# xo projection and MLP of the first block as one stage, w_up's products by one level of Strassen's scheme

### What does this kernel compute?

```python
o = jnp.einsum("bhsm,bmhd->bshd", probs, v).reshape(bsz, s, D_MODEL)
x = x + o @ w_xo                                     # 1024 x 1024
hm = rms_norm(x, norm_mlp[i])
x = x + jnp.square(jax.nn.relu(hm @ w_up[i])) @ w_down[i]   # 1024 x 4096, 4096 x 1024
```

### What does the change do?

`xo_mlp` replaces `add_product` for xo and `mlp`; one block in place of two, all of it written out without loops. `MlpStream` replaces `Weights` there.

- A weight is used in operations of [128, 4, 128], half of K. Five ring slots hold hi and lo of an operation (`RING`), three raw slots still take 512 KB (`RAW`). ACT rounds (`round`), POOL makes the rest (`rest`); both are 512 columns. Five operations are split in the attention stage by POOL.
- w_up in pairs: two raw units hold A11, A12 and A21, A22, the halves of K by two tiles of columns. POOL forms four sums of them (`sum_into`). The activation side is h's halves of K by the halves of positions: b11, b21, b22 and the differences t1 (in h's place), t2, t3, t4 in buffers behind the fixed tensors. Seven products P0 to P6 of 12 matmuls (4 rows of K x 3, one half of positions) replace 96 matmuls of two tiles. They accumulate in five PSUM banks A, B, C, D, E, some of which ACT (`seed_u`, `seed_last`) or DVE (`add_fifth`, `end_fifth`) has filled from another bank before.
- Eight groups of two pairs, each followed by the 8 tiles of w_down over 4 rows of K (24 matmuls a tile); banks 5 to 7 take w_down's halves in turn. DVE adds each half to x.
- The norm: column sums by PE of one column a tile (`pe_columns`), root's argument and reciprocal on DVE, spread by PE, kept by ACT; the factor's reciprocal is applied after the square: DVE takes max(p, 0) times it, then times max(p, 0) (`evict`).
- `late`'s squares go to two buffers of their own, and POOL splits w_in_2's first two tiles behind `used` of the last operations.
- The memory for DMA descriptors that the framework sets aside is 1024 in place of 16384.

```diff
-                            w_up.ready(pe, i, u)
-                            wait(pe, taken, (g * pairs + i) * 4 + (2 * u - 2))
-                            if not w_up.skip(i, u):
-                                w_up.multiply(pe, u, [c.ps[:, 2 * u], c.ps[:, 2 * u + 1]], c.h_hi, c.h_lo).then_inc(c.tile_done, 1)
...
+RAW, RING = 3, 5
+HK = KT // 2
+GROUPS = 8
...
+        if unit < KT:
+            return 2 * unit + 2
+        g, m = divmod(unit - KT, 8)
+        if m >= 4:
+            return self.down_pool(g, 2 * (m - 4) + 1) + 1
+        return self.pair_pool(g, m // 2) + (self.LO6 if m % 2 else self.SUM5)
...
+    def round(self, act, o):
+        if o >= self.total:
+            return
+        kind, unit, m, count = self.place(o)
+        wait(act, self.used, o - RING + 1)
+        at_unit, src = self.source(o)
+        if at_unit is None:
+            act.wait_ge(self.pooled, count + self.SUMS[m])
+        else:
+            self.wait_loaded(act, at_unit)
+        act.copy(self.hi(o)[:], src).then_inc(self.rounded, 1)
...
+    def rest(self, pool, o):
+        at_unit, src = self.source(o)
+        pool.wait_ge(self.rounded, o + 1)
+        pool.tensor_tensor(self.lo(o)[:], src, self.hi(o)[:].bitcast(F32), ALU.subtract).then_inc(self.pooled, 1)
+    def sum_into(self, pool, o, a, b, op, after):
+        wait(pool, self.used, o - RING + 1)
+        wait(pool, self.pooled, after)
+        pool.tensor_tensor(self.sum(o), a, b, op).then_inc(self.pooled, 1)
...
+        self.wait_loaded(pool, unit + 1)
+        self.sum_into(pool, o + 1, a21, a22, ALU.add, 0)
+        self.wait_loaded(pool, unit)
+        self.rest(pool, o)
+        self.sum_into(pool, o + 3, s1, a11, ALU.subtract, count + self.SUM1)
+        self.rest(pool, o + 1)
+        self.rest(pool, o + 2)
+        self.sum_into(pool, o + 4, a21, a11, ALU.subtract, 0)
+        self.sum_into(pool, o + 5, a12, s2, ALU.subtract, count + self.SUM3)
+        for m in (3, 4, 5, 6):
+            self.rest(pool, o + m)
...
+    def product(self, pe, o, out, hi, lo, start=True, stop=True, before=None):
+        pe.wait_ge(self.pooled, self.ready(o))
+        w_hi, w_lo = self.hi(o), self.lo(o)
+        for k in range(HK):
+            if before:
+                before(k)
+            for w, a in ((w_hi, hi), (w_hi, lo), (w_lo, hi)):
+                last = pe.matmul(out, w[:, k], a(k), start=start and k == 0 and w is w_hi and a is hi,
+                                 stop=stop and k == HK - 1 and w is w_lo, skip_group_check=True)
...
+            for unit in range(RAW, s.units):
+                s.fetch(sp, unit)
+            for u in range(2):
+                sp.wait_ge(s.pooled, s.released(s.units - RAW + u))
+                late.weights.fetch(sp, u, 0)
+        @block.gpsimd
+        def _(pool):
+            for o in range(RING, 2 * KT):
+                s.rest(pool, o)
+            for g in range(GROUPS):
+                for q in range(2):
+                    s.pool_pair(pool, g, q)
+                for n in range(KT):
+                    s.rest(pool, s.down_op(g, n))
+            for u in range(2):
+                pool.wait_ge(s.used, s.total - 2 + u)
+                late.weights.split_tile(pool, 0, u)
+            late.weights.ahead = 2
...
+                if p:
+                    pe.wait_ge(hid_ready, 4 * p - 3)
+                else:
+                    pe.wait_ge(added, KT - 1)
+                s.product(pe, o, ps[:, A], *b11, before=after_split(h_split, 0)).then_inc(s.used, 1)
+                wait(pe, hid_ready, 4 * p - 2)
+                s.product(pe, o + 1, ps[:, E], *t1, before=after_split(t_split, 0)).then_inc(s.used, 1)
+                pe.wait_ge(xcopied, 3 * p + 1)
+                s.product(pe, o + 2, ps[:, A], *b21, start=False, before=after_split(h_split, HK)).then_inc(s.used, 1)
+                s.product(pe, o + 3, ps[:, B], *t2_at, start=False, before=after_split(t_split, HK)).then_inc(s.used, 1)
+                if p == 0:
+                    norm.pe_columns(pe)
+                pe.wait_ge(xadded, 2 * p + 1)
+                s.product(pe, o + 4, ps[:, B], *t3_at, start=False, before=after_split(t_split, 2 * HK)).then_inc(s.used, 1)
+                if p == 0:
+                    norm.pe_spread(pe, 0)
+                s.product(pe, o + 5, ps[:, C], *b22, start=False).then_inc(s.used, 1)
+                if p == 0:
+                    norm.pe_spread(pe, 1)
+                pe.wait_ge(xcopied, 3 * p + 3)
+                s.product(pe, o + 6, ps[:, DD], *t4_at, start=False, before=after_split(t_split, 3 * HK)).then_inc(s.used, 1)
...
+                for k in range(HK):
+                    for place, h in enumerate(down_halves(0)):
+                        pe.wait_ge(hid_ready, done + (4, 4, 7 - h, 6 + 2 * (1 - h))[k] if k != 2 else done + (5, 7)[h])
+                        for w, a in ((w_hi, hid_hi), (w_hi, hid_lo), (w_lo, hid_hi)):
+                            last = pe.matmul(ps[:, bank_of(g, 0, place)], w[:, k], a[:, k, half[h]],
+                                             start=k == 0 and w is w_hi and a is hid_hi, stop=k == HK - 1 and w is w_lo)
...
+                act.wait_ge(added, k + 1)
+                if k < HK:
+                    act.activation(c.h_hi[:, k, half[0]], c.x[:, k, half[0]], ACT.Copy, scale=gain(k)).then_inc(h_rounded, 1)
+                    act.wait_ge(diffed, k + 1)
+                    act.activation(c.h_hi[:, k, half[1]], ps[:, 4 + k % 2], ACT.Copy, scale=gain(k)).then_inc(t_rounded, 1)
+                else:
+                    wait(act, t_split, k - 1 if k >= HK + 2 else 0)
+                    scaled(k, form_bank(k))
+                    act.activation(c.h_hi[:, k], c.x[:, k], ACT.Copy, scale=gain(k)).then_inc(h_rounded, 1)
+                    if k > HK:
+                        round_t2(k - HK - 1)
+                norm.square(act, k)
+            round_t2(HK - 1)
+            def seed_u(p):
+                act.wait_ge(s.used, s.pair_op(p // 2, p % 2) + 1)
+                wait(act, xadded, 2 * p)
+                act.copy(ps[:, B], ps[:, A]).then_inc(xcopied, 1)
...
+            o = s.pair_op(0, 0)
+            seed_u(0)
+            s.round(act, o + 4)
+            keep_fifth(0)
+            s.round(act, o + 5)
+            begin_third(0)
+            begin_third(1)
+            for k in range(HK):
+                round_third(k)
+                if k + 2 < HK:
+                    begin_third(k + 2)
+            s.round(act, o + 6)
+            begin_fourth(0)
+            begin_fourth(1)
+            round_fourth(0)
+            begin_fourth(2)
+            seed_last(0)
+            norm.act_keep(act, 0)
+            round_fourth(1)
+            begin_fourth(3)
+            s.round(act, o + 7)
+            round_fourth(2)
+            round_fourth(3)
+            norm.act_keep(act, 1)
+            s.round(act, o + 8)
+            round_hidden(0, 0, 0, 0, A)
+            s.round(act, o + 9)
+            round_hidden(0, 1, 1, 1, E)
+            round_hidden(0, 2, 0, 1, C)
+            s.round(act, o + 10)
+            round_hidden(0, 3, 1, 0, DD)
...
+                    seed_u(p)
+                    s.round(act, o + 4)
+                    keep_fifth(p)
+                    s.round(act, o + 5)
+                    s.round(act, o + 6)
+                    round_hidden(p, 0, 0, 0, A)
+                    s.round(act, o + 7)
+                    seed_last(p)
+                    s.round(act, o + 8)
+                    round_hidden(p, 1, 1, 1, E)
+                    s.round(act, o + 9)
+                    round_hidden(p, 2, 0, 1, C)
+                    s.round(act, o + 10)
+                    round_hidden(p, 3, 1, 0, DD)
...
+                dve.wait_ge(s.used, 2 * k + 2)
+                dve.tensor_tensor(c.x[:, k], c.x[:, k], ps[:, 2 * (k % 2):2 * (k % 2) + 2, :].rearrange("p b n -> p (b n)"),
+                                  ALU.add).then_inc(added, 1)
+                if k < HK:
+                    dve.wait_ge(added, k + 1)
+                    dve.tensor_tensor(ps[:, 4 + k % 2], c.x[:, k, half[1]], c.x[:, k, half[0]], ALU.subtract).then_inc(diffed, 1)
+                if k:
+                    split_b(k - 1)
+                    if k <= HK:
+                        split_t1(k - 1)
+                    else:
+                        form_t2(k - 1 - HK)
+                        if k > HK + 1:
+                            split_t(t2, 1, k - 2 - HK, 6 + k % 2)
+                if k > 1:
+                    norm.dve_add(dve, k - 1)
+            form_t2(HK - 1)
+            split_b(KT - 1)
+            split_t(t2, 1, HK - 2, 6)
+            split_t(t2, 1, HK - 1, 7)
+            norm.dve_total(dve)
...
+            form_t3(0)
+            form_t3(1)
+            split_t(t3, 2, 0, 5)
+            form_t3(2)
+            split_t(t3, 2, 1, 6)
+            add_fifth(0)
+            form_t3(3)
+            split_t(t3, 2, 2, 5)
+            norm.dve_invert(dve)
```

(57 more changed lines are left out.)

433 lines of the change are left out of this document (315 added, 118 removed).

### What does the profiler show before the change?

How to read it: one execution, slowest core, us unless ns; L and a number is a source line. 1 busy time by engine, 2 the same in 40 slices (tenths; PEclk the granted TensorE clock), 3 DMA queues, 4 the chain that set the end, 5 groups by cost and what they waited for, 6 DMA issues and landing times. The chain is left out here.

```text
span 3067.1 us, 48431 instructions
## 1 busy us (share of the span) xinstructions
PE 2940.0 (96%) x20270; PEld 2330.9 (76%) x20270; DVE 1510.3 (49%) x1510; ACT 769.7 (25%) x1106; POOL 1127.4 (37%) x632
## 2 busy tenths in 40 slices
PE   7999888999999999999999999999999799989999
PEld 6776777778878767788888888777887677866677
DVE  6454443233375343741615235677678433357561
ACT  5433232320011032100100001324233332357410
POOL 1331223444344412444444444411221453435552
PEclk8999999999999999999999999999999999999999
DMA  6243332442141101111111111122233534321143
GB/s 213 75 134 114 96 93 78 139 121 69 40 139 55 55 28 42 48 48 42 50 45 48 48 48 48 42 62 83 84 102 95 164 106 126 114 86 63 57 139 124
DMA packets 324919, 258.05 MB, mean 84 GB/s; under 512 B 46754, under 2 KB 285529, under 8 KB 324746
## 3 DMA queue, kind: packets, MB, share of 16 engines
q1 hardware_dynamic: 324490, 255.47, 27.7%
q10 hardware_dynamic: 256, 0.07, 0.0%
HBM read 191.79 MB, written 63.31 MB: 83 GB/s over the span
## 5 line engine op out<-in xcount | busy, mean ns | idle before, releaser
L160 POOL TENSOR_TENSOR w_hi<-w_raw,ones 128x1024 fp32r<-128x1024 f32 x162 | 392.0, 2420 | 1080.5 <-PE ps L279 798.1
L279 PE MATMUL ps<-h_hi,w_hi 128*128 128x512 f32 x2096 | 670.1, 401 | 7.3 <-POOL w_lo L176 3.7
L279 PE MATMUL ps<-h_lo,w_hi 128*128 128x512 f32 x2096 | 647.4, 390 | 0.0
L279 PE MATMUL ps<-h_hi,w_lo 128*128 128x512 f32 x2096 | 646.6, 390 | 0.0
L279 PEld LDWEIGHTS ps<-h_hi,w_hi 128*128 128x128 f32 x2096 | 392.2, 188 | 119.1 <-issue 35.9
L279 PEld LDWEIGHTS ps<-h_lo,w_hi 128*128 128x128 f32 x2096 | 394.3, 188 | 83.8
L279 PEld LDWEIGHTS ps<-h_hi,w_lo 128*128 128x128 f32 x2096 | 394.0, 188 | 82.9
L163 POOL TENSOR_TENSOR w_lo<-w_raw,w_hi 128x1024 fp32r<-128x1024 f32 x162 | 426.4, 2632 | 12.7
L176 POOL TENSOR_TENSOR w_lo<-w_raw,w_hi 128x1024 fp32r<-128x1024 f32 x30 | 73.1, 2437 | 306.3 <-ACT w_hi L171 306.3
L736 ACT CAST hid_hi<-w_raw 128x512 f32 (+1 forms) x64 | 39.7, 622 | 574.2 <-DVE w_raw L764 574.2
L279 PE MATMUL ps<-branch_hi,w_hi 128*128 128x512 f32 x512 | 161.9, 397 | 6.5 <-POOL w_lo L163 2.0
(11 more groups left out here) (505 smaller groups left out, 4197.3 us busy)
## 6 DMA issues: line engine op xcount, KB each, us to landing
w_raw<-in_w_in_dram SPq DMA_DIRECT2D x91, 512.0 KB, 4.9
w_raw<-in_w_up_dram SPq DMA_DIRECT2D x32, 512.0 KB, 4.0
w_raw<-in_w_down_dram SPq DMA_DIRECT2D x32, 512.0 KB, 4.1
kv_raw<-in_w_kv_dram SPq DMA_DIRECT2D x16, 512.0 KB, 5.3
mix_gates<-mix_sig SPq DMA_DIRECT2D x16, 512.0 KB, 3.0
mix_gate_b<-mix_gates SPq DMA_DIRECT2D x32, 256.0 KB, 4.1
mix_gates<-w_raw SPq DMA_DIRECT2D x16, 512.0 KB, 2.8
x_in<-in_x_dram SPq DMA_DIRECT2D x8, 512.0 KB, 9.4
```

The costliest lines, as they stand in the source:

```text
L160: pool.tensor_tensor(c.w_hi[:, s], c.w_raw[:, s], c.ones[:].unsqueeze(1).broadcast_to([P, KT, P]), ALU.mult).then_inc(c.w_rounded, 1)
L279: last = pe.matmul(o, w[:, s, k], a[:, k - offset, (half + h) * width:(half + h + 1) * width], start=(k == kts[0] and w is c.w_hi and a is ...
```

### What were the times without the change?

| | |
|---|---|
| median of 3 runs | 3066.21 us |
| runs | 3064.24, 3066.21, 3067.56 us |
| profiled execution, span from first to last instruction | 3067.1 us (no time of its own is listed; the span lies within the three runs) |
| PE busy | 2940.0 us, 96% |
| DVE, ACT, POOL busy | 1510.3, 769.7, 1127.4 us |
| attention, first tile of xo | 1096 to 1176 us |
| xo, the rest | 1177 to 1259 us |
| w_up and w_down | 1259 to 1968.5 us |
| first tile of w_in_2, then the next block | 1968.5, 1983 us |

### What did the forecast say?

TensorE, busy 96% of the span, was taken to bound the kernel. Rewritten stretch -8.0, clock +1.3 and end +1.8 gave -4.9 on the profiled 3067.1: 3061 us, its own range 3054 to 3069, with rivals 3051 to 3075.

### Faster or slower?

Change in run time: -0.24%.

The changed kernel takes 3061.7 us, the median of 9 runs (3056.69 to 3064.12); the kernel before took 3068.14 in the 9 runs that stand beside them (3061.78 to 3071.22). The ratio is 0.9976, with 0.9967 to 0.9985 as its 95% interval: faster by 6.4 us or 0.24%, against a forecast of 4.9. By the prediction's own bound for faster, 0.2%, that is only just over it. The two profiled spans, 3056.2 and 3067.1 us, lie 10.9 apart, so I first ask which part of that is the change's.

The account below looks back on a forecast made before the run.

Parts of the forecast that it names:

- Pace and products: w_up: 12 matmuls take 2.72 us on h, 2.80 on t2 to t4; 1344 replace 1536, removing 39.7 us.
- The wait inside each pair: Before P4, TensorE waits for DVE's add_fifth: 1.11 us (0.8 to 1.5) in 15 pairs, 16.7 us in all.
- The first pair: Making t2 to t4 on DVE delays TensorE: second pair starts 35.85 us after xo's end; start costs 19 us.
- The third rival: Pairs and first pair: DVE operations writing PSUM cost 1.2 us, not 0.69; +18 us, 3079; chance 0.12 with unrolling and SP's order.
- The clock after the first pair: Second pair's start: TensorE's clock falls after the first pair's long gaps, costing +1.3 us (0 to 3).
- The end: Last w_down tiles: POOL's split of w_in_2 slows DVE's adds, PE waits 2.9 us, next block starts late: +1.8 us.
- the low bound: End of the stage, -5 us: split misses DVE's adds, next block starts 2.0 earlier, its eight matmuls take 3.0, not 6.0.
- Sum: Whole kernel: -8.0 + 1.3 + 1.8 = -4.9 us on the profiled 3067.1, giving 3061 us.
- Signs that missed: Expected in the profile after: first w_down 57 to 58 us after xo's end, w_down's end after 700 to 704 us.
- The clock rival: In every pair the 1.1 us wait lowers TensorE's clock: 25 us more, 3086 us; chance 0.04.
- The smooth end: Rival at the stage's end: POOL's split misses DVE's adds (-5 for +1.8), pair's wait 1.0 us: 3053 us; chance 0.18.

Follow-up runs that it names:

- e1: Changed kernel with P3 put between the two halves of P2 in 15 of the 16 pairs: 3043.76 us, ratio to the kernel before 0.9913.
- e9: Changed kernel with the add into bank C before P4 done twice in 15 pairs, each behind the one before: 3070.53 us, one run.
- e6: Changed kernel with POOL's split of w_in_2's second tile moved to the start of the next block: 3063.46 us, ratio to the kernel before 0.9984.
- e4: Changed kernel with h moved 32 bytes off its multiple of 64, other areas keeping their remainders: 3090.85 us.
- e8: Changed kernel without two of the three differences forming each t4 row, output wrong: first w_down product 54.56 us after xo's end, 5.2 sooner; one run.
- e7: Changed kernel with the add into bank C before P4 done three times in 15 pairs: 3098.49 us, one run.

### Why was the prediction right, and where it was not?

- **Pace and products.** Right: 2.72 on h, 2.80 on t2, t3, t4 (in the rows above P5 takes 2.75, its first matmuls keeping P4's pace, and P6 2.82). That t tiles would be slow "as they lie where branch and hidden tiles lie" held, though the reason was not known: the remainder by 256 of their address.
- **The wait inside each pair.** 1.11 forecast, 1.08 measured, in 15 pairs, no other gap; steady groups 85.67 for 85.6. e1 took it away and got its price back. (The prediction's list of what is given back, 17 + 19 - 3 + 3, is 36 and not 35: the second pair's wait is in both the 17 and the 19. Its sum of -4.9 counts it once.)
- **The first pair.** P2 9.3 us after T (9.1), gap 3.67 (3.7). The second pair starts at 37.3, forecast 35.85. The step that failed is a price: "0.69 (0.73 where it waits for its own last)". The formings of t rows take more; DVE's rows of one that stood alone behind a wait for ACT, and of six:

```profile
1273.62 0.76 DVE L1179 SCALAR_TENSOR_TENSOR ps<-x_t,vec,ps 128x512 f32<-128x512 f32 x1 [0.76 <-ACT ps L1043]
...
1278.56 4.83 DVE L1179 SCALAR_TENSOR_TENSOR ps<-x_t,vec,ps 128x512 f32<-128x512 f32 x6
```

  4.83 / 6 = 0.80 each, 0.07 above my price, and the 20 of them are 1.4 us. It is neither the place that they write nor the wait for their own last: add_fifth writes PSUM too and takes 0.70, and the one that stood alone takes 0.76. What they have and the 0.69 ones lack is an operand of one gain a partition (vec); the same stands in L1169, 1.28 for 1024 columns, where the add of L1207 takes 1.22. No run takes that operand away, so this cause is not shown. The third rival named the formings too, but with 0.5 for each and PSUM as the reason.
- **The clock after the first pair.** 1.3 forecast; P0 to P2 of the second pair take 10.25 us (1295.51 to 1305.76) for 36 matmuls that need 8.16: 2.1, all of it in P0. But the 1.4 us that P1 was to wait for E's split (35.85 + 2.72 to 39.95) are hidden in that slow P0; no gap stands there, while e9, whose P0 is faster, waits 0.93 us for E's split. So from the second pair's start to P1's it is 4.8 us, where the forecast has 2.72 + 1.4 + 1.3 = 5.4. w_down starts at 59.8, where 57.6 + 1.3 gives 58.9: 1.45 late at the pair's start, less this 0.6.
- **The end.** The wait (2.9 forecast, 2.67 us by the starts at 1959.43 and 1962.33) and its cause were right, and e6 shows the cause. The last link was not: "DVE is done 26.0 after tile 5's end, then 1.45 to the next block". DVE was, after 25.4. But the 2.51 us gap lowered the clock for PE (1.46 us), a price that my own gave for gaps of 2.7 and that I left out; so PE's early product, ending at 1977.7, came behind DVE (1976.7) and set the block's end. The block starts 27.9 after tile 5's end (27.4). That fall does not always come: behind the same gap of 2.50 us the 12 matmuls took 2.90 to 2.92 us in e4, e8 and e9, and there the block starts 15.9 us after the end of this wait and not 16.9. And since PE then idled 1.53 us only, its clock stayed up and the sums took 2.9 less, a gain that I had tied to the low bound alone.
- **Sum.** In the stage -5.8 for -4.9: first pair, groups and end 2.0 later than forecast, the sums 2.9 faster. Errors of both signs, none above 3 us, on a change of 6: that the total came so near is in part luck.
- **Signs that missed.** The first w_down was to start 57 to 58 us after xo's end and w_down to end after 700 to 704; it was 59.8 and 708.4. Of the 7.0 us above 701.4, 2.2 are the first pair, 4.1 the last wait (2.67) and the slow clock behind it (1.46), the rest the groups.
- **The clock rival** stays out: with gaps 0.73 us longer (e9) the clock still held, with gaps 1.47 longer (e7) it did not. **The smooth end** did not come: POOL's split fell on DVE's adds.
